# Four of eight k-pairs as seven-product units in alternating order, the fourth sum of weights made by an accumulating DMA

## The chip, the cores and the metric

The kernel runs on one core of a Trainium2 chip, in float32. The metric is the device time of one execution in microseconds (us), as the median of several runs. Engines are called PE (TensorE), VectorE (DVE), ScalarE (ACT), POOL (GpSimd) and SP (SyncE, which issues most DMAs). Each engine works through its own list of instructions in order; semaphores join them.

## The reference

One layer with 256 tokens and a model width of 2048: a feed-forward block at half weight, an mLSTM mixer, a second feed-forward block, a last norm.

```python
def swiglu_ffn(x, g, w_in, w_out):
    a, b = jnp.split(rmsnorm(x, g) @ w_in, 2, axis=-1)
    return (jax.nn.silu(a) * b) @ w_out

def reference(...):
    ...
        h = h + FFN_RESIDUAL_WEIGHT * swiglu_ffn(h, ffn_norm[i, 0], ffn_w_in[i, 0], ffn_w_out[i, 0])
        ...
        h = h + y
        h = h + FFN_RESIDUAL_WEIGHT * swiglu_ffn(h, ffn_norm[i, 1], ffn_w_in[i, 1], ffn_w_out[i, 1])
    return rmsnorm(h, final_norm)
```

`w_in` is 2048 x 11264 (columns of a, then of b), `w_out` 5632 x 2048. The change concerns the product with `w_in` alone, in both feed-forward blocks ("layers" below: i = 0 and 1).

## The kernel before

**Split operands.** Every large product is made of three matmuls: an operand is kept as a high part (a rounded copy made by ScalarE) and a low part (raw minus high, a subtraction on VectorE), and `product` adds hi·hi, hi·lo and lo·hi. One product is 128 tokens x 128 of k x 512 columns.

**Groups and units.** The first 512 columns of a and b go a plain way (the opening of a layer). The other ten column groups (`ffn_in_rest`, on PE) take k in eight pairs: pair k joins the k-blocks k and k + 8. A pair has four weight blocks (two of a, two of b) and two token halves, so eight products. A *plain unit* makes these eight. A *seven-product unit* makes them in Strassen's manner from seven, with sums of token sides (`s_hi`, `s_lo`, made once in a layer) and sums of weight blocks, which are made for each unit: `mix_weights` on VectorE writes four blocks of `mixed` in three steps (blocks 0 and 1; block 2; block 3 = a raw block less block 2). Results stand in seven PSUM banks p1 to p7; at a group's end VectorE's `drain_products`, `drain_left`, `drain_right`, `drain_last` add them up, ScalarE applies silu, `gate_hidden` multiplies, and PE turns the result (`turn_hidden`) for ScalarE's `keep_hidden`.

**Items and slots.** A plain unit needs one set of high and low parts (one *item*, two halves), a seven-product unit two (the straight one with three raw blocks, and the mixed one with four). There are three slots for items, three for raw weights, and one `mixed`. ScalarE may write a half of item n when PE has used that half of item n − 3 (`pair_used`); VectorE follows ScalarE (`pair_high`), PE follows VectorE (`pair_low`). SP loads the raw blocks of unit n when unit n − 3 is done.

**Order.** The order is written out by hand in the `ffn_in` functions of ScalarE and VectorE. Before, units come as plain, seven, plain, seven, plain, seven, plain, plain, and drains of a group stand behind the straight subtraction of the next group's first seven-product unit. VectorE's list for a unit is `mix_weights`, `low_straight`, `low_mixed` twice; ScalarE's is `high_straight`, `high_mixed` twice. POOL has next to nothing to do in this stage.

Of the kernel before, what the change touches and what calls it, by code (L numbers as in the profile page):

```python
# [5 lines left out]
F32 = mybir.dt.float32  # L6
# [6 lines left out]
P = 128  # L13
F_AT = 32
COLS = 512
# [3 lines left out]
UNITS = (("plain", 3), ("seven", 0), ("plain", 4), ("seven", 1), ("plain", 5), ("seven", 2),  # L19
         ("plain", 6), ("plain", 7))  # L20
SEVENS, PLAINS = 3, 5
FIRST_ITEM = (0, 1, 3, 4, 6, 7, 9, 10)
ITEMS = 11
# [4 lines left out]
def trunk_program(nc, x, ffn_norm, ffn_w_in, ffn_w_out, mix_norm, a_w_in, a_b_if, a_head_norm,  # L28
# [54 lines left out]
    with ExitStack() as ctx:  # L83
# [16 lines left out]
        gain_rows = sb("gain_rows", [3 * KD, P])  # L100
        first_rows = sb("first_rows", [KD, P])
# [40 lines left out]
        with ExitStack() as side_place:  # L142
            def sp_(name, shape, dt=F32):
                return side_place.enter_context(nc.sbuf_tensor(name, shape, dt))

            sp_("side_pad", [P, KF, SEQ])
            d_sum = sp_("d_sum", [P, 2, PLAINS, P])
            sp_("side_pad2", [P, 25 * SEQ])
            u_all = sp_("u_all", [P, KD, SEQ])
            s_sum = sp_("s_sum", [P, 4, SEVENS, P])  # L150
# [8 lines left out]
        with ExitStack() as gate_place:  # L159
# [7 lines left out]
            select = gp("select", [HEADS, HEADS, P], F32R)  # L167
        with ExitStack() as end_place:
# [3 lines left out]
        ctx.enter_context(nc.sbuf_tensor("place_fence", [P, 98, SEQ], F32))  # L172
# [38 lines left out]
        mixed_ready = sem("mixed_ready")  # L211
        sides_summed = sem("sides_summed")
# [142 lines left out]
        def _(pool):  # L355
# [10 lines left out]

            pool.wait_ge(pair_used, PAIR_HALVES)
# [30 lines left out]

            pool.wait_ge(pair_used, 2 * PAIR_HALVES)
# [17 lines left out]
        def _(pe):  # L417
# [76 lines left out]
            def plain_unit(i, group, u, k):  # L494
# [3 lines left out]
                first, last = u == 0, u == len(UNITS) - 1  # L498
                done = DRAINS * (GROUPS * i + group)
                if first and group:  # L500
                    pe.wait_ge(drained, done - 2)
                elif first:
                    pe.wait_ge(silu_ready, SILUS[i] + 1)
                pe.wait_ge(pair_low, halves(i, n) + 1)
                for b, kk in enumerate((k, k + HALF_K)):
                    for bank, tok in ((p2, T0), (p4, T1)):
                        mm = product(bank, u_hi[:, kk, tok], u_lo[:, kk, tok], hi[:, b], lo[:, b],
                                     first and b == 0, last and b == 1)
                mm.then_inc(pair_used, 1)
                if first and group:  # L510
                    pe.wait_ge(drained, done)
                elif first and i == 0:
                    pe.wait_ge(gains_ready, 2)
                pe.wait_ge(pair_low, halves(i, n) + 2)
                for b, kk in enumerate((k, k + HALF_K)):
                    mm = product(p5, u_hi[:, kk, T1], u_lo[:, kk, T1], hi[:, 2 + b], lo[:, 2 + b],
                                 first and b == 0, last and b == 1)
                if last:
                    mm.then_inc(right_summed, 1)
                for b in range(2):  # L520
                    mm = product(p3, d_hi[:, b, k - SEVENS], d_lo[:, b, k - SEVENS], hi[:, 2 + b],
                                 lo[:, 2 + b], first and b == 0, last and b == 1)
                mm.then_inc(pair_used, 1)

            def seven_unit(i, group, u, k):
# [3 lines left out]
                first, last = k == 0, k == SEVENS - 1  # L529
                pe.wait_ge(pair_low, halves(i, n) + 2)  # L530
                product(p1, u_hi[:, k, T0], u_lo[:, k, T0], hi[:, 0], lo[:, 0], first, last)
                product(p2, u_hi[:, k + HALF_K, T0], u_lo[:, k + HALF_K, T0], hi[:, 1], lo[:, 1],
                        False, False).then_inc(pair_used, 1)
                product(p3, s_hi[:, 3, k], s_lo[:, 3, k], hi[:, 2], lo[:, 2], False, False)\
                    .then_inc(pair_used, 1)
                hi, lo = hi_slots[(n + 1) % SLOTS], lo_slots[(n + 1) % SLOTS]
                if first and group == 0:
                    pe.wait_ge(tile_ready, R_HID[i] - R_HID1 + 1)
                pe.wait_ge(pair_low, halves(i, n + 1) + 1)
                product(p5, s_hi[:, 0, k], s_lo[:, 0, k], hi[:, 0], lo[:, 0], False, False)  # L540
                product(p7, s_hi[:, 2, k], s_lo[:, 2, k], hi[:, 1], lo[:, 1], first, last)\
                    .then_inc(pair_used, 1)
                pe.wait_ge(pair_low, halves(i, n + 1) + 2)
                product(p6, s_hi[:, 1, k], s_lo[:, 1, k], hi[:, 2], lo[:, 2], first, last)
                product(p4, u_hi[:, k + HALF_K, T1], u_lo[:, k + HALF_K, T1], hi[:, 3], lo[:, 3],
                        False, False).then_inc(pair_used, 1)

            def ffn_in_rest(i):
# [4 lines left out]
                for group in range(GROUPS):  # L553
                    for u, (kind, k) in enumerate(UNITS):
# [4 lines left out]
                        if u == 1 or u == 2:  # L559
                            turn_hidden(i, group, u - 1)  # L560
# [181 lines left out]
        def _(act):  # L742
# [94 lines left out]
            def high_mixed(i, group, u, half):  # L837

                n, s = item(group, u) + 1, SEVENS * (GROUPS * i + group) + UNITS[u][1]
                act.wait_ge(mixed_ready, 3 * s + (3 if half else 1))  # L840
                free(i, n, half)
                at = slice(2 * half, 2 * half + 2)
                nc.scalar.activation(hi_slots[n % SLOTS][:, at], mixed[:, at], ACT.Copy)\  # L843
# [9 lines left out]
            def keep_first(i, group):  # L853

                act.wait_ge(pair_used, halves(i, item(group, 5)) + 1)
# [14 lines left out]
            def ffn_in(i):  # L870
# [10 lines left out]
                for group in range(GROUPS):  # L881
                    if group == 0:
                        high_plain(i, group, 0, 0)
                        high_plain(i, group, 0, 1)
                    high_straight(i, group, 1)
                    high_mixed(i, group, 1, 0)
                    if group:
                        silu(i, group - 1)
                    high_mixed(i, group, 1, 1)
                    high_plain(i, group, 2, 0)  # L890
                    high_plain(i, group, 2, 1)
                    high_straight(i, group, 3)
                    keep_hidden(i, group, 0)
                    high_mixed(i, group, 3, 0)
                    high_mixed(i, group, 3, 1)
                    high_plain(i, group, 4, 0)
                    high_plain(i, group, 4, 1)
                    keep_hidden(i, group, 1)
                    high_straight(i, group, 5)
                    high_mixed(i, group, 5, 0)  # L900
                    high_mixed(i, group, 5, 1)
                    high_plain(i, group, 6, 0)
# [775 lines left out]
```

## Time and profile before

| | |
|---|---|
| Median of 3 runs | 1840.58 us (1840.19 to 1841.08) |
| The profiled execution | 1839.55 us |
| its span, first to last instruction | 1837.5 us |
| PE busy | 1820.7 us (99%) |
| VectorE busy | 1314.6 us (72%) |
| ScalarE busy | 938.8 us (51%) |
| POOL busy | 38.2 us (2%) |
| Mean granted TensorE clock | 0.999 |

Busy shares are means over stages. Matmuls overlap: the listed duration of one is longer than the distance to the next, so the cost of one is read from the starts. The same holds for VectorE and ScalarE, whose instructions follow each other by a little less than their duration. A row of the timeline may merge several instructions (x2) and gives in brackets how long the engine stood idle before, and what released it.

### The profile page before, as it was taken

The page shows a single profiled execution, that of the slowest core. Times are in us where ns is not written, and L with a number is a line of the kernel's source. Part 1 is how long each engine was busy: PE and PEld are TensorE (multiplying, and loading weights), DVE is VectorE, ACT ScalarE, POOL GpSimd, SP SyncE. Part 2 cuts the span into 40 slices and gives each one's busy share as a digit, 9 for nine tenths or more (in the row PEclk, how much of TensorE's full clock was granted, in tenths as well). Part 3 has the DMA queues.
Part 4 walks back from the last instruction along what each step waited for, and adds up shares of the span by engine and source line. Part 5 has one row for each costly group of instructions (what it writes and reads, how often), then busy time and mean ns, then how long its engine had stood idle before and what let it go on. Part 6 is the DMA issues. An engine that isn't in the chain of part 4 may idle for free.

```text
span 1837.5 us, 21636 instructions
## 1 busy us (share of the span) xinstructions
PE 1820.7 (99%) x8228; PEld 1506.1 (82%) x8228; DVE 1314.6 (72%) x1470; ACT 938.8 (51%) x1040; POOL 38.2 (2%) x52
## 2 busy tenths in 40 slices
PE   8999999999999999999999999999999999999998
PEld 6888888888888888888888888888888888888886
DVE  7888888888855554555477757888888888754444
ACT  6555555555654444444445445555555555653442
POOL 0000000000100000000000000000000000000000
PEclk9999999999999999999999999999999999999999
DMA  7666555665556565557645456666665566556664
GB/s 230 222 210 206 196 197 184 197 200 199 178 182 200 190 191 182 166 169 206 192 140 149 160 183 190 211 207 207 204 202 187 184 205 202 194 188 198 194 193 137
DMA packets 180607, 350.68 MB, mean 191 GB/s; under 512 B 10848, under 2 KB 11040, under 8 KB 180256
## 3 DMA queue, kind: packets, MB, share of 16 engines
q1 hardware_dynamic: 179952, 348.17, 59.3%
q0 software_dynamic: 432, 1.18, 0.3%
q8 instruction: 63, 1.03, 0.2%
q14 instruction: 32, 0.26, 0.0%
q10 hardware_dynamic: 128, 0.03, 0.0%
HBM read 347.24 MB, written 2.10 MB: 190 GB/s over the span
## 4 chain that ended last, share of the span: by engine, by line
PE 98%; DVE 1%; ACT 1%; issue 0%; DMA 0%; DVEq 0%; ACTq 0%
PE acc L426 49%; PE acc L490 8%; PE acc L488 8%; PE acc L489 8%; PE aux L490 7%; PE aux L488 7%; PE aux L489 7%; PE aux L483 1%; PE aux L455 1%; PE aux L699 1%; PE aux L649 0%; PE aux L687 0%; DMA h<-in_x_dram 0%; ACT sums L787 0%; ACT u_hi L765 0%
## 5 line engine op out<-in xcount | busy, mean ns | idle before, releaser
L1139 DVE TENSOR_TENSOR w_lo<-raw,w_hi 128x1024 fp32r<-128x1024 f32 x336 | 410.8, 1228 | 330.0 <-ACT w_hi L750 327.5
L750 ACT ACTIVATE w_hi<-raw 128x1024 fp32r<-128x1024 f32 x336 | 354.4, 1059 | 349.7 <-PE acc L426 339.7
L426 PE MATMUL acc<-w_hi,g_hi 128*128 128x512 f32 x704 | 274.9, 390 | 0.0
L426 PE MATMUL acc<-w_hi,g_lo 128*128 128x512 f32 x704 | 274.0, 389 | 0.0
L426 PE MATMUL acc<-w_lo,g_hi 128*128 128x512 f32 x704 | 273.9, 389 | 0.0
L426 PE MATMUL acc<-w_hi,u_hi 128*128 128x512 f32 x512 | 203.9, 398 | 2.8 <-DVE w_lo L1139 2.8
L426 PE MATMUL acc<-w_hi,u_lo 128*128 128x512 f32 x512 | 200.2, 391 | 0.0
L426 PE MATMUL acc<-w_lo,u_hi 128*128 128x512 f32 x512 | 200.2, 391 | 0.0
L1221 DVE TENSOR_TENSOR w_lo<-raw,w_hi 128x1024 fp32r<-128x1024 f32 x112 | 135.2, 1222 | 51.2 <-ACT w_hi L825 51.2
L825 ACT ACTIVATE w_hi<-raw 128x1024 fp32r<-128x1024 f32 x112 | 116.4, 1057 | 87.1 <-PE aux L490 46.1
L426 PEld LDWEIGHTS acc<-w_hi,g_lo 128*128 128x128 f32 x704 | 132.1, 188 | 27.4
L426 PEld LDWEIGHTS acc<-w_lo,g_hi 128*128 128x128 f32 x704 | 132.2, 188 | 27.2
L426 PEld LDWEIGHTS acc<-w_hi,g_hi 128*128 128x128 f32 x704 | 132.2, 188 | 27.3
L488 PE MATMUL acc<-w_hi,u_hi 128*128 128x512 f32 x358 | 140.7, 393 | 0.0
L490 PE MATMUL acc<-w_hi,u_lo 128*128 128x512 f32 x358 | 139.6, 390 | 0.0
L489 PE MATMUL acc<-w_lo,u_hi 128*128 128x512 f32 x358 | 139.4, 389 | 0.0
L426 PEld LDWEIGHTS acc<-w_hi,u_hi 128*128 128x128 f32 x512 | 96.6, 189 | 22.6 <-issue 2.8
L426 PEld LDWEIGHTS acc<-w_hi,u_lo 128*128 128x128 f32 x512 | 96.5, 189 | 20.6
L426 PEld LDWEIGHTS acc<-w_lo,u_hi 128*128 128x128 f32 x512 | 96.7, 189 | 18.9
L1238 DVE TENSOR_TENSOR w_lo<-mixed,w_hi 128x1024 fp32r<-128x1024 f32 x72 | 85.7, 1218 | 1.8 <-ACT w_hi L843 0.2
L843 ACT ACTIVATE w_hi<-mixed 128x1024 fp32r<-128x1024 f32 x72 | 74.5, 1053 | 17.9 <-PE acc L490 17.9
L834 ACT ACTIVATE w_hi<-raw 128x1536 fp32r<-128x1536 f32 x28 | 41.8, 1491 | 75.6 <-PE aux L490 66.8
(227 smaller groups left out, 3231.6 us busy)
## 6 DMA issues: line engine op xcount, KB each, us to landing
raw<-in_ffn_w_in_dram SPq DMA_DIRECT2D x248, 512.0 KB, 4.5
raw<-in_ffn_w_out_dram SPq DMA_DIRECT2D x176, 512.0 KB, 4.6
raw_more<-in_ffn_w_in_dram SPq DMA_DIRECT2D x104, 512.0 KB, 4.5
raw<-in_a_w_in_dram SPq DMA_DIRECT2D x96, 512.0 KB, 4.3
raw<-in_a_w_out_dram SPq DMA_DIRECT2D x32, 512.0 KB, 4.5
h<-in_x_dram SPq DMA_DIRECT2D x4, 512.0 KB, 8.8
final_gain<-in_final_norm_dram POOLq DMA_DIRECT2D x1, 1024.0 KB, 5.3
out_dram<-h SPq DMA_DIRECT2D x1, 1024.0 KB, 3.9
```

The lines of the kernel that those rows point to most:

```text
L426: mm = nc.tensor.matmul(acc[:, TT * (c % 2) + t, :], s[:, k, tok], w[:, ring, kk, :], start=(k == 0 and n == 0), stop=(k == GK * granules ...
L455: mm = nc.tensor.transpose(ps[:, at:at + P], block_, ident[:, :])
L488: nc.tensor.matmul(bank, side_hi, wide_hi, start=start, stop=False)
L489: nc.tensor.matmul(bank, side_hi, wide_lo, start=False, stop=False)
L490: return nc.tensor.matmul(bank, side_lo, wide_hi, start=False, stop=stop)
L750: nc.scalar.activation(w_hi[:, n % RING], raw[:, n % RING], ACT.Copy)\
L825: nc.scalar.activation(hi_slots[n % SLOTS][:, at], raw_slots[unit % SLOTS][:, at], ACT.Copy)\
L834: nc.scalar.activation(hi_slots[n % SLOTS][:, 0:3], raw_slots[unit % SLOTS][:, 0:3], ACT.Copy)\
L843: nc.scalar.activation(hi_slots[n % SLOTS][:, at], mixed[:, at], ACT.Copy)\
L1139: nc.vector.tensor_tensor(w_lo[:, n % RING], raw[:, n % RING], w_hi[:, n % RING].bitcast(F32), ALU.subtract)\
L1221: nc.vector.tensor_tensor(lo_slots[n % SLOTS][:, at], raw_slots[unit % SLOTS][:, at], hi_slots[n % SLOTS][:, at].bitcast(F32), ALU.subtract)\
L1238: nc.vector.tensor_tensor(lo_slots[n % SLOTS][:, at], mixed[:, at], hi_slots[n % SLOTS][:, at].bitcast(F32), ALU.subtract)\
```

## The change

A fourth k-pair becomes a seven-product unit, and the order becomes seven, plain, seven, plain and so on through group after group. The step that made block 3 of `mixed` leaves VectorE. In its place ScalarE writes −(block 2) into block 3 (`negate_mixed`), POOL issues a DMA that adds the raw weight block from DRAM to it (`add_weights`, 256 KB), and block 3 gets a high and low copy of its own (`high_added`, `low_added`); the other three mixed blocks are copied in one instruction of 1536 elements. The products of a seven-product unit's second item are made in the order p5, p7, p6, p4, with p4 alone using block 3. `drain_products` moves into the next group, behind its first straight subtraction. PE's first products of a group wait for `first_kept`, then for the left drain, then for all drains. `gain_rows` and `first_rows` move to shared memory.

```diff
+UNITS = (("seven", 0), ("plain", 4), ("seven", 1), ("plain", 5),
+         ("seven", 2), ("plain", 6), ("seven", 3), ("plain", 7))
+SEVENS, PLAINS = 4, 4
...
+            def add_weights(i):
+                for n in range(GROUPS * SEVENS):
+                    group, k = divmod(n, SEVENS)
+                    at = (group + 1) * COLS
+                    pool.wait_ge(mixed_negated, SEVENS * GROUPS * i + n + 1)
+                    pool.dma_start(mixed[:, 3], w_in[i][:, k + HALF_K, at:at + COLS], accum_op=ALU.add)\
+                        .then_inc(mixed_added, 16)
...
+                if first and group:
+                    pe.wait_ge(first_kept, GROUPS * i + group)
...
+                product(p1, u_hi[:, k, T0], u_lo[:, k, T0], hi[:, 0], lo[:, 0], first, last)
+                if first and group:
+                    pe.wait_ge(drained, done - 2)
+                product(p2, u_hi[:, k + HALF_K, T0], u_lo[:, k + HALF_K, T0], hi[:, 1], lo[:, 1],
+                        first, False).then_inc(pair_used, 1)
                 if first and group:
                     pe.wait_ge(drained, done)
...
+            def negate_mixed(i, group, u):
+
+                s = SEVENS * (GROUPS * i + group) + UNITS[u][1]
+                act.wait_ge(mixed_ready, 2 * s + 2)
+                if s:
+                    pg, pu = (group, u - 2) if u else (group - 1, 6)
+                    act.wait_ge(pair_low, halves(i, item(pg, pu) + 2))
+                nc.scalar.activation(mixed[:, 3], mixed[:, 2], ACT.Copy, scale=-1.0)\
+                    .then_inc(mixed_negated, 1)
...
+            def high_added(i, group, u):
+
+                n, s = item(group, u) + 1, SEVENS * (GROUPS * i + group) + UNITS[u][1]
+                act.wait_ge(mixed_added, 16 * (s + 1))
+                free(i, n, 1)
+                nc.scalar.activation(hi_slots[n % SLOTS][:, 3], mixed[:, 3], ACT.Copy)\
+                    .then_inc(pair_high, 1)
...
-                dve.wait_ge(mixed_ready, 3 * s + 2)
-                nc.vector.tensor_tensor(mixed[:, 3], src[:, 1], mixed[:, 2], ALU.subtract)\
-                    .then_inc(mixed_ready, 1)
```

**ScalarE in mid-group**, one plain unit, one seven-product unit and the next plain unit. `w_hi` is the high part, `mixed` the sums, L840 a copy of a plain half, L849 the straight copy, L859 the negation, L867 the three mixed blocks, L875 the added block (lines of the changed kernel). Before:

```order
L825 ACTIVATE w_hi<-raw 128x1024 [waits pair_used,left_landed1]
L825 ACTIVATE w_hi<-raw 128x1024 [waits pair_used,right_landed1]
L850 ACTIVATE g<-aux 128x512 [waits hidden_turned]
L834 ACTIVATE w_hi<-raw_more 128x1536 [waits right_landed2,pair_used,left_landed2]
L843 ACTIVATE w_hi_more<-mixed 128x1024 [waits pair_used,mixed_ready] x2
```

Now:

```order
L840 ACTIVATE w_hi_more<-raw_more 128x1024 [waits pair_used,left_landed2]
L882 ACTIVATE g<-aux 128x512 [waits hidden_turned]
L840 ACTIVATE w_hi_more<-raw_more 128x1024 [waits pair_used,right_landed2]
L849 ACTIVATE w_hi<-raw 128x1536 [waits right_landed0,pair_used,left_landed0]
L859 ACTIVATE mixed<-mixed 128x512 [waits pair_low,mixed_ready]
L867 ACTIVATE w_hi<-mixed 128x1536 [waits pair_used,mixed_ready]
L875 ACTIVATE w_hi<-mixed 128x512 [waits pair_used,mixed_added]
L840 ACTIVATE w_hi_more<-raw 128x1024 [waits pair_used,left_landed1]
```

The two mixed copies became three instructions, the first of them a negation, the last one waiting for the DMA (`mixed_added`), and the next plain unit's copies stand behind it; `keep_hidden` (g) now stands between a plain unit's halves.

**VectorE at a group's start**, from the straight subtraction of the first seven-product unit to the first plain unit. `tile` and `sums` are written by the drains and the gate. Before:

```order
L1229 TENSOR_TENSOR w_lo_more<-raw_more,w_hi_more 128x1536
L1275 TENSOR_TENSOR tile<-acc,sums 128x1024
L1238 TENSOR_TENSOR w_lo<-mixed,w_hi 128x1024
L1282 TENSOR_TENSOR sums<-aux,sums 128x1024
L1289 TENSOR_TENSOR sums<-aux,sums 128x512
L1238 TENSOR_TENSOR w_lo<-mixed,w_hi 128x1024
L1211 SCALAR_TENSOR_TENSOR tile<-sums,rstd,tile 128x512 x2
L1221 TENSOR_TENSOR w_lo<-raw,w_hi 128x1024 x2
```

Now:

```order
L1263 TENSOR_TENSOR w_lo<-raw_more,w_hi 128x1536
L1304 TENSOR_TENSOR sums<-acc,sums 128x512
L1306 TENSOR_TENSOR sums<-acc,sums 128x512
L1271 TENSOR_TENSOR w_lo<-mixed,w_hi 128x1536
L1313 TENSOR_TENSOR tile<-acc,sums 128x1024
L1320 TENSOR_TENSOR sums<-aux,sums 128x1024
L1327 TENSOR_TENSOR sums<-aux,sums 128x512
L1279 TENSOR_TENSOR w_lo<-mixed,w_hi 128x512
L1244 SCALAR_TENSOR_TENSOR tile<-sums,rstd,tile 128x512 x2
L1255 TENSOR_TENSOR w_lo_more<-raw,w_hi_more 128x1024 x2
```

All five drains now stand between the straight subtraction and the one of the added block.

## Rows read from the trace of the kernel before

**Rows 1.** The page: busy time of PE (part 1), the chain by engine (part 4)

```profile
PE 1820.7 (99%) x8228; PEld 1506.1 (82%) x8228; DVE 1314.6 (72%) x1470; ACT 938.8 (51%) x1040; POOL 38.2 (2%) x52
...
PE 98%; DVE 1%; ACT 1%; issue 0%; DMA 0%; DVEq 0%; ACTq 0%
```

**Rows 2.** Windows, one group: length, busy per engine, clock, DMA share, GB/s

```profile
96.24:138.69 42.45, 42.45 (x193) 35.14 (x192) 37.00 (x36) 23.68 (x25) 0.00 (x0) 1.00 0.60 198
```

**Rows 3.** Timeline (start, duration, engine, line, operation), PE: stage's start, four products, stage's end

```profile
58.95 0.39 PE L488 MATMUL acc<-w_hi,u_hi 128*128 128x512 f32 x1
...
102.08 0.39 PE L488 MATMUL acc<-w_hi_more,u_hi 128*128 128x512 f32 x1
...
102.76 0.39 PE L488 MATMUL acc<-w_hi_more,u_hi 128*128 128x512 f32 x1
...
483.42 0.39 PE L426 MATMUL acc<-w_hi,g_hi 128*128 128x512 f32 x1
```

**Rows 4.** Timeline, VectorE in mid-group: mixing, straight, mixed, then a plain half

```profile
120.03 1.22 DVE L1253 TENSOR_TENSOR mixed<-raw 128x1024 f32<-128x1024 f32 x1
121.28 0.69 DVE L1256 TENSOR_TENSOR mixed<-raw,mixed 128x512 f32<-128x512 f32 x1
122.01 0.69 DVE L1258 TENSOR_TENSOR mixed<-raw,mixed 128x512 f32<-128x512 f32 x1
122.62 1.75 DVE L1229 TENSOR_TENSOR w_lo<-raw,w_hi 128x1536 fp32r<-128x1536 f32 x1
124.29 2.35 DVE L1238 TENSOR_TENSOR w_lo<-mixed,w_hi 128x1024 fp32r<-128x1024 f32 x2
126.84 1.23 DVE L1221 TENSOR_TENSOR w_lo_more<-raw_more,w_hi_more 128x1024 fp32r<-128x1024 f32 x1 [0.20 <-ACT w_hi_more L825]
```

**Rows 5.** Timeline, VectorE: first straight subtraction of the layer; a group's drains and gate

```profile
60.83 1.76 DVE L1229 TENSOR_TENSOR w_lo<-raw,w_hi 128x1536 fp32r<-128x1536 f32 x1 [0.99 <-ACT w_hi L834]
...
92.31 0.68 DVE L1266 TENSOR_TENSOR sums<-acc,sums 128x512 f32<-128x512 f32 x1
93.03 0.69 DVE L1268 TENSOR_TENSOR sums<-acc,sums 128x512 f32<-128x512 f32 x1
...
99.51 1.22 DVE L1275 TENSOR_TENSOR tile<-acc,sums 128x1024 f32<-128x1024 f32 x1
100.65 1.22 DVE L1238 TENSOR_TENSOR w_lo<-mixed,w_hi 128x1024 fp32r<-128x1024 f32 x1
101.78 1.22 DVE L1282 TENSOR_TENSOR sums<-aux,sums 128x1024 f32<-128x1024 f32 x1
103.10 0.69 DVE L1289 TENSOR_TENSOR sums<-aux,sums 128x512 f32<-128x512 f32 x1
103.71 1.22 DVE L1238 TENSOR_TENSOR w_lo<-mixed,w_hi 128x1024 fp32r<-128x1024 f32 x1
104.84 1.41 DVE L1211 SCALAR_TENSOR_TENSOR tile<-sums,rstd,tile 128x512 f32<-128x512 f32 x2
106.17 1.22 DVE L1221 TENSOR_TENSOR w_lo_more<-raw,w_hi_more 128x1024 fp32r<-128x1024 f32 x1
```

**Rows 6.** Timeline, ScalarE: first straight copy of the layer; `keep_hidden`, two copies of 1024 elements

```profile
59.23 1.49 ACT L834 ACTIVATE w_hi<-raw 128x1536 fp32r<-128x1536 f32 x1 [4.40 <-PE acc L426]
...
112.24 0.60 ACT L850 ACTIVATE g<-aux 128x512 f32<-128x512 f32 x1 [1.59 <-PE aux L483]
112.73 2.00 ACT L843 ACTIVATE w_hi<-mixed 128x1024 fp32r<-128x1024 f32 x2
```

**Rows 7.** DMAs issued by POOL: size, median us to landing; below, the gw DMAs' extremes

```profile
gw<-in_a_w_in_dram POOLq DMA_DIRECT2D x8, 16.0 KB, 3.5
gate_bias<-in_a_b_if_dram POOLq DMA_DIRECT2D x1, 0.1 KB, 2.5
final_gain<-in_final_norm_dram POOLq DMA_DIRECT2D x1, 1024.0 KB, 5.3
...
DMA to landing us min/median/max: 3.1/3.5/4.2
```

More of the change, by code:

```diff
@@ L497, in plain_unit @@
                 hi, lo = hi_slots[n % SLOTS], lo_slots[n % SLOTS]
[L498 to L503, printed above, removed]
+                last = u == len(UNITS) - 1
                 pe.wait_ge(pair_low, halves(i, n) + 1)
@@ L507, in plain_unit @@
                         mm = product(bank, u_hi[:, kk, tok], u_lo[:, kk, tok], hi[:, b], lo[:, b],
-                                     first and b == 0, last and b == 1)
+                                     False, last and b == 1)
                 mm.then_inc(pair_used, 1)
[L510 to L513, printed above, removed]
                 pe.wait_ge(pair_low, halves(i, n) + 2)
@@ L516, in plain_unit @@
                     mm = product(p5, u_hi[:, kk, T1], u_lo[:, kk, T1], hi[:, 2 + b], lo[:, 2 + b],
-                                 first and b == 0, last and b == 1)
+                                 False, last and b == 1)
                 if last:
@@ L521, in plain_unit @@
                     mm = product(p3, d_hi[:, b, k - SEVENS], d_lo[:, b, k - SEVENS], hi[:, 2 + b],
-                                 lo[:, 2 + b], first and b == 0, last and b == 1)
+                                 lo[:, 2 + b], False, last and b == 1)
                 mm.then_inc(pair_used, 1)
@@ L881, in ffn_in @@
                 for group in range(GROUPS):
[L882 to L886, printed above, removed]
+                    high_straight(i, group, 0)
+                    negate_mixed(i, group, 0)
+                    high_mixed(i, group, 0)
+                    high_added(i, group, 0)
                     if group:
                         silu(i, group - 1)
-                    high_mixed(i, group, 1, 1)
@@ new lines, in ffn_in @@
+                    keep_hidden(i, group, 0)
+                    high_plain(i, group, 3, 1)
+                    high_straight(i, group, 4)
+                    negate_mixed(i, group, 4)
+                    high_mixed(i, group, 4)
+                    high_added(i, group, 4)
+                    high_plain(i, group, 5, 0)
+                    keep_hidden(i, group, 1)
+                    high_plain(i, group, 5, 1)
+                    high_straight(i, group, 6)
+                    negate_mixed(i, group, 6)
```

176 lines of the change are left out of this document (88 added, 88 removed).

## Prediction

> **What bounds the kernel now.** I read the page's busy times and its chain first, then one group of the first feed-forward layer by windows, then that group's timeline engine by engine, and last the list of DMAs. The chain lies on PE for 98% of the span [rows 1], so only two things can move the time: matmuls taken off PE, and a wait that is put in front of it. One group of the stage that is changed takes 42.45 us, and in it PE is never idle, VectorE works 37.00 us and ScalarE 23.68 us [rows 2]. So VectorE has 5.4 us to spare in a group, and ScalarE 18.8 us. A matmul starts 0.227 us after the last one (three in 0.68 us [rows 3]), although each is listed as 0.39 us: one product (hi·hi, hi·lo, lo·hi) costs 0.68 us of PE. The stage runs from 58.95 to 483.42 us in the first layer, 424.5 us for ten groups [rows 3], and there are two layers. The reader is to see a PE that is full, a VectorE that is nearly full, and rows of VectorE that follow each other with almost no gap [rows 4, 5].
>
> **What is removed.** A plain unit is eight products, a seven-product unit seven. Before, a group was 5·8 + 3·7 = 61 products, after it is 4·8 + 4·7 = 60; the list of PE's instructions shows the same, 60 matmuls fewer in all. That is 20 products of 0.68 us, 13.6 us in two layers. A group on PE would then take 42.45 − 0.68 = 41.77 us, or 10.44 us for each pair of a seven-product and a plain unit. On VectorE the third step of the mixing goes (0.7 us each), but there is one more unit to mix; counted by starts, its work in a group becomes about 38 us, 1 us more than now. By busy time alone everything still fits, on ScalarE too (some 28 us, counted the same way).
>
> **What is added.** The fourth sum of a unit's weights was one VectorE step. It is now a loop through four queues: ScalarE writes the negated sum (`negate_mixed`), POOL waits for it and issues a DMA that adds the weights in, ScalarE waits for its landing in `high_added`, VectorE then makes the low part in `low_added`. Call D the time from POOL's issue to the landing. Everything stands in order: behind `high_added` on ScalarE are the copies of the next plain unit (and `silu`), behind `low_added` on VectorE are the plain unit's subtractions and the next `mix_weights`, and that mixing starts the next DMA. So D lies on a cycle that no buffer shortens, since there is one `mixed` and each engine takes its list in order.
>
> The cycle, from the start of one mixing: 1.25 us to its second step, 0.69 us for that [rows 4]; a hand-off of 0.1 us (a subtraction starts at 60.83 us, after a copy that ended at 59.23 + 1.49 [rows 5, 6]); the negation 0.60 us, taken from a copy of 512 elements [rows 6]; a hand-off to POOL, D, and one back, 0.1 us each. The copy of the added block thus starts at 2.84 + D. From there: 0.49 us until the next copy can start, 1.05 us for the plain unit's first half [rows 6], 0.11 us hand-off, two subtractions of 1.13 us [rows 4], so 3.91 us, and the next mixing starts. The cycle is **6.75 + D**. In two of four pairs `keep_hidden` stands between the plain unit's two copies, which delays the second half: 7.06 + D. Under the DMA VectorE has only two subtractions of 1536 elements, 1.67 us each [rows 4]. PE asks for a pair every 10.44 us, so a pair falls behind as soon as D is over about 3.5 us.
>
> The pair at a group's start is different: the five drains and the gate stand in its list. By starts: mixing 1.86, straight 1.67, `drain_products` 1.33, mixed 1.67, left 1.14, right 1.32, last 0.61, added 0.61, gate 1.33, plain 2.26 us [rows 4, 5], together 13.8 us. There the DMA is hidden (10 us of VectorE lie between the mixing's first step and the added block), but VectorE falls 3.4 us behind PE, and the other three pairs must win that back. They can only if 3·10.44 + 10.44 exceeds 2·7.06 + 6.75 + 13.8 + 3D, that is D under about 2.4 us. This is the point of the whole change: **not the work, but the latency of one DMA.**
>
> **The sum for a layer** when VectorE's list is the bound. Start: the first unit's mixed blocks wait for the opening's last slot, which comes free at 59.23 us [rows 6]; copy 1.49, hand-off 0.11, subtractions 1.67 + 0.61 + 2.26 us, so the second mixing starts at 65.4 us, 6.4 us after the stage began. Then nine group starts of 13.8 = 124.2 us; 30 other pairs, 20·7.06 + 10·6.75 + 30D = 208.7 + 30D. End: PE still needs 4.4 us after the last subtraction (8·0.68 less the 1.0 us by which it started on the first half); and it waits some 1.6 us more for `drain_left`, behind which VectorE has 6.0 us of work. Together 345.3 + 30D, against 424.5 us: the layer changes by **30D − 79.2 us**.
>
> **D** is not in the trace. The rows nearest to it are POOL's own DMAs [rows 7]: 2.5 us for 0.1 KB, 3.1 to 4.2 us (median 3.5) for 16 KB, 5.3 us for 1024 KB. The new one moves 256 KB and also reads what it adds to, which no row shows. Between the medians at 16 and 1024 KB a straight line gives 3.5 + 1.8·240/1008 = 3.9 us. I take 3.9, and for the range 2.5 to 5.3; a gain is not excluded, since at 2.5 us the cycle just fits.
>
> With 3.9 us: 30·3.9 − 79.2 = 37.8 us in a layer, 75.6 us in two. On the profiled execution, 1839.55 us (span 1837.5 us and 2 us around it), that is 1915.2 us; the median of the runs is 1.0 us above that execution, so 1916 us. The price of the trace's ends: D = 2.5 gives −8 us, 3.1 gives +28, 4.2 gives +94, 5.3 gives +160 us.
>
> The Trainium skill, "DMA: Bandwidth & Descriptors" (Anatomy of one DMA — SWDGE (gpsimd) path), gives a GpSimd DMA as about 2.0 us and the bytes over 436 GB/s, an estimate of 2.6 us here, by which the sum would give 1838 us. The rows do not agree with it: it would make 2.04 us of the 16 KB that took 3.1 us at least, and 4.4 us of the 1024 KB that took 5.3 us.
>
> **Edits at no cost.** The p5, p7, p6, p4 products only change their order. At a group's start PE now needs all drains after two products (1.36 us) where it had four; the last drain starts when PE's last plain product ends and takes 0.69 us [rows 5], so 0.5 us is left; without it each group would lose up to 0.7 us. The rows of gains move to another place in memory; no wait is added for it. SP's queue has the same loads in the same number, and the 80 new DMAs stand on POOL's queue, where nothing is queued behind them until the layer ends.
>
> **Rivals.** *The DMA is short and PE stays the bound.* If payload and addition cost nothing over the smallest DMA of POOL (2.5 us [rows 7]) the three pairs win the drains' time back. Then each layer gains ten products less the wait at its start (the mixed blocks are ready at 62.6 us, PE has done three products at 61.0 us): 6.8 − 1.6 = 5.2 us, 10.4 us in all, 1830 us. It decides below D = 2.4 us. For it speaks that VectorE's and ScalarE's busy times fit; against it that all eight 16 KB DMAs took 3.1 us or more.
>
> *No change*: D between 2.58 and 2.70 us, about 1840 us. The page cited above would have it so, at 2.6 us.
>
> *The addition makes the DMA slow*, over the 1024 KB row, since it reads twice and shares the engines with weight loads: at D = 7 us +262 us, 2102 us. Against it: a quarter of that row's bytes.
>
> *The change does not do what it says* is excluded by the list of instructions: 60 matmuls fewer, 40 new DMAs in each layer.
>
> **How the numbers follow.** Forecast (D from 2.7 to 5.3 us) 0.66; long DMA 0.14; short 0.14; no change 0.06. Changes under 0.2% (3.7 us) count as none, about what a measurement of this kernel can tell. So faster 0.14, same 0.06, slower 0.80. The range goes from the floor with PE bound (1830, rounded down to 1829) to D = 5.0 us (1982, rounded up to 1985); some 0.18 is left out above.
>
> **What would show it.** Right: in a group of the changed kernel, ScalarE's added copy idle until the DMA's landing, VectorE idle before `low_added` or before the plain unit that follows, PE idle before plain units and at group starts, groups of 46 to 47 us, and D in the list of DMAs near 4 us. Three more things can be read there singly: the cycle between two mixings (10.7 to 11.0 us), the group-start pair (13.8 us), the stage's start (6.4 us). Wrong: PE without idle time in the groups at 41.8 us each, which means D under 2.4 us, or an idle PE while the DMA has long landed, which would mean that another wait than the DMA's bounds the cycle.

## The result, and the profile after

The changed kernel takes 1961.43 us (median of six runs, 1957.93 to 1963.7) against 1840.73 us (median of six; one took 5542.8 us, the other five 1840.19 to 1841.08): a ratio of 1.0655, with a 95% interval of 1.0641 to 1.067. The forecast of 1916 us had the direction right, and the range to 1985 us held the time; the loss is 120.7 us where 75 were forecast. The profiled execution took 1963.57 us, its span is 1961.8 us.

The page of the changed kernel: busy time (part 1), POOL's DMA queue (part 3), the chain by engine and by line (part 4), the groups behind the landing (part 5) and the new DMA (part 6):

```profile
PE 1870.9 (95%) x8168; PEld 1518.2 (77%) x8168; DVE 1352.4 (69%) x1470; ACT 995.0 (51%) x1140; POOL 106.2 (5%) x132
...
q0 software_dynamic: 11952, 22.16, 7.8%
...
PE 55%; DVE 18%; DMA 12%; issue 7%; ACT 7%; ACTq 0%; DVEq 0%; SPq 0%
PE acc L439 44%; DMA mixed<-in_ffn_w_in_dram 11%; DVE w_lo_more L1255 4%; DVE mixed L1294 4%; ACT w_hi_more L840 4%; DVE mixed L1297 2%; ACT mixed L859 2%; DVE w_lo L1263 2%; PE acc L501 1%; PE acc L502 1%; PE acc L503 1%; PE aux L501 1%; PE aux L503 1%; PE aux L502 1%; DVE sums L1320 1%
...
L875 ACT ACTIVATE w_hi<-mixed 128x512 fp32r<-128x512 f32 x80 | 50.5, 631 | 269.9 <-DMA mixed<-in_ffn_w_in_dram 269.9
L1279 DVE TENSOR_TENSOR w_lo<-mixed,w_hi 128x512 fp32r<-128x512 f32 x80 | 55.2, 690 | 139.5 <-ACT w_hi L875 139.5
...
mixed<-in_ffn_w_in_dram POOLq DMA_DIRECT2D x80, 256.0 KB, 4.3
```

The chain was 98% PE [rows 1]. Now it leaves PE through the two stages and runs round the loop that the change builds: DMA, ScalarE, VectorE, ScalarE's negation, DMA. ScalarE waits 269.9 us for landings and VectorE 139.5 us for the copies behind them. VectorE's busy time hardly moved; it is the order that holds it.

One group by windows (the columns are those of [rows 2]), and PE's waits in the whole run (for what, us in total, times, the longest):

```profile
103.51:151.06 47.55, 44.50 (x186) 35.72 (x185) 38.81 (x37) 26.57 (x30) 3.44 (x4) 0.93 0.66 199
```

```profile
PE acc L501 <- DVE tile L1313: 39.6, 18, 2.4
PE aux L501 <- DVE sums L1327: 15.5, 18, 1.2
PE acc L501 <- DVE w_lo_more L1255: 7.5, 16, 0.5
PE acc L501 <- DVE w_lo L1279: 4.3, 6, 1.6
```

A group lasts 47.55 us where it lasted 42.45 [rows 2]; this one is the shortest of the 18 stretches between the groups' first mixings, which average 48.49 us. So it is, though VectorE has only 38.81 us of work in it and ScalarE 26.57. All four rows of PE's waits are for VectorE, and most stand at the 18 later group starts (two drains, L1313 and L1327): there VectorE is latest, behind the drains in its list.

VectorE's timeline from one mixing to the next, ScalarE's and POOL's rows of the same pair:

```profile
117.49 1.22 DVE L1294 TENSOR_TENSOR mixed<-raw 128x1024 f32<-128x1024 f32 x1
118.74 0.69 DVE L1297 TENSOR_TENSOR mixed<-raw,mixed 128x512 f32<-128x512 f32 x1
119.35 1.75 DVE L1263 TENSOR_TENSOR w_lo<-raw,w_hi 128x1536 fp32r<-128x1536 f32 x1
121.51 1.76 DVE L1271 TENSOR_TENSOR w_lo<-mixed,w_hi 128x1536 fp32r<-128x1536 f32 x1 [0.41 <-ACT w_hi L867]
125.29 0.69 DVE L1279 TENSOR_TENSOR w_lo<-mixed,w_hi 128x512 fp32r<-128x512 f32 x1 [2.02 <-ACT w_hi L875]
126.24 1.23 DVE L1255 TENSOR_TENSOR w_lo_more<-raw_more,w_hi_more 128x1024 fp32r<-128x1024 f32 x1 [0.26 <-ACT w_hi_more L840]
127.67 1.23 DVE L1255 TENSOR_TENSOR w_lo_more<-raw_more,w_hi_more 128x1024 fp32r<-128x1024 f32 x1 [0.20 <-ACT w_hi_more L840]
128.81 1.22 DVE L1294 TENSOR_TENSOR mixed<-raw 128x1024 f32<-128x1024 f32 x1
```

```profile
119.46 0.63 ACT L859 ACTIVATE mixed<-mixed 128x512 f32<-128x512 f32 x1 [2.79 <-DVE mixed L1297]
120.00 1.47 ACT L867 ACTIVATE w_hi<-mixed 128x1536 fp32r<-128x1536 f32 x1
124.62 0.63 ACT L875 ACTIVATE w_hi<-mixed 128x512 fp32r<-128x512 f32 x1 [3.15 <-DMA mixed<-in_ffn_w_in_dram]
```

```profile
120.39 0.86 POOL L375 DMA_DIRECT2D mixed<-in_ffn_w_in_dram  x1 [13.12 <-ACT mixed L859]
```

The loop can be read off the starts: the mixing at 117.49, the negation at 119.46, POOL's issue at 120.39, the copy of the landed block at 124.62, VectorE idle 2.02 us until 125.29, and the next mixing 11.32 us after the last. PE asks for a pair every 10.44 us.

### The profile page after: what moved, and what is told of

It is laid out like the page before. It is cut to its first block, busy times and chain, and to the rows that moved or that the text cites. A ratio compares the mean times of both kernels' runs of the same rounds, so it can differ in the third digit from the quotient of the medians.

```text
span 1961.8 us, 21834 instructions
## 1 busy us (share of the span) xinstructions
PE 1870.9 (95%) x8168; PEld 1518.2 (77%) x8168; DVE 1352.4 (69%) x1470; ACT 995.0 (51%) x1140; POOL 106.2 (5%) x132
## 3 DMA queue, kind: packets, MB, share of 16 engines
q0 software_dynamic: 11952, 22.16, 7.8%
## 4 chain that ended last, share of the span: by engine, by line
PE 55%; DVE 18%; DMA 12%; issue 7%; ACT 7%; ACTq 0%; DVEq 0%; SPq 0%
PE acc L439 44%; DMA mixed<-in_ffn_w_in_dram 11%; DVE w_lo_more L1255 4%; DVE mixed L1294 4%; ACT w_hi_more L840 4%; DVE mixed L1297 2%; ACT mixed L859 2%; DVE w_lo L1263 2%; PE acc L501 1%; PE acc L502 1%; PE acc L503 1%; PE aux L501 1%; PE aux L503 1%; PE aux L502 1%; DVE sums L1320 1%
## 5 line engine op out<-in xcount | busy, mean ns | idle before, releaser
L1172 DVE TENSOR_TENSOR w_lo<-raw,w_hi 128x1024 fp32r<-128x1024 f32 x336 | 409.8, 1226 | 325.2 <-ACT w_hi L765 322.8
L439 PE MATMUL acc<-w_hi,u_hi 128*128 128x512 f32 x512 | 204.1, 399 | 2.8 <-DVE w_lo L1172 2.8
L439 PE MATMUL acc<-w_hi,u_lo 128*128 128x512 f32 x512 | 200.7, 392 | 0.0
L439 PE MATMUL acc<-w_lo,u_hi 128*128 128x512 f32 x512 | 200.4, 391 | 0.0
L875 ACT ACTIVATE w_hi<-mixed 128x512 fp32r<-128x512 f32 x80 | 50.5, 631 | 269.9 <-DMA mixed<-in_ffn_w_in_dram 269.9
L1271 DVE TENSOR_TENSOR w_lo<-mixed,w_hi 128x1536 fp32r<-128x1536 f32 x80 | 140.5, 1756 | 24.9 <-ACT w_hi L867 24.9
L1279 DVE TENSOR_TENSOR w_lo<-mixed,w_hi 128x512 fp32r<-128x512 f32 x80 | 55.2, 690 | 139.5 <-ACT w_hi L875 139.5
L1255 DVE TENSOR_TENSOR w_lo_more<-raw,w_hi_more 128x1024 fp32r<-128x1024 f32 x108 | 129.7, 1223 | 15.9 <-ACT w_hi_more L840 15.9
L501 PE MATMUL acc<-w_hi_more,u_hi 128*128 128x512 f32 x320 | 127.8, 399 | 7.7 <-DVE w_lo_more L1255 7.5
L859 ACT ACTIVATE mixed<-mixed 128x512 f32<-128x512 f32 x80 | 50.7, 633 | 154.1 <-DVE mixed L1297 154.1
L502 PE MATMUL acc<-w_lo_more,u_hi 128*128 128x512 f32 x320 | 125.3, 391 | 0.0
L503 PE MATMUL acc<-w_hi_more,u_lo 128*128 128x512 f32 x320 | 125.2, 391 | 0.0
L867 ACT ACTIVATE w_hi<-mixed 128x1536 fp32r<-128x1536 f32 x80 | 118.0, 1475 | 5.6 <-PE acc L439 5.6
```

What stands on the lines that cost most here:

```text
L439: mm = nc.tensor.matmul(acc[:, TT * (c % 2) + t, :], s[:, k, tok], w[:, ring, kk, :], start=(k == 0 and n == 0), stop=(k == GK * granules ...
L501: nc.tensor.matmul(bank, side_hi, wide_hi, start=start, stop=False)
L502: nc.tensor.matmul(bank, side_hi, wide_lo, start=False, stop=False)
L503: return nc.tensor.matmul(bank, side_lo, wide_hi, start=False, stop=stop)
L859: nc.scalar.activation(mixed[:, 3], mixed[:, 2], ACT.Copy, scale=-1.0)\
L867: nc.scalar.activation(hi_slots[n % SLOTS][:, 0:3], mixed[:, 0:3], ACT.Copy)\
```

## Experiments on the DMA: what it takes, and what the kernel pays for it

Theory: the loss is the DMA's latency in a loop that no buffer shortens. First rival: it is the new order of the units, with or without a DMA. Second: it is the load that the DMA puts on the queues. The first four kernels are the changed kernel with one edit each, one run each; before ran at 1840.53 us beside them. Runs of one kernel with the DMA differ by some us (1957.93 to 1963.7 above), so a difference of 5 us between two of them shows little.

**No DMA.** The copy of the added block waits for the negation alone.

```
-            add_weights(0)
-            add_weights(1)
-                act.wait_ge(mixed_added, 16 * (s + 1))
+                act.wait_ge(mixed_negated, s + 1)
```

> The 80 accumulating DMAs are left out, so the fourth sum lacks its raw block; everything else of the change stands, the order of units, the negation and the waits of the drains too. Theory (the latency of the DMA on VectorE's cycle): with D = 0 the cycle of a pair is under 7 us and PE takes a pair every 10.4 us, so PE is the bound again: 1828 to 1838 us, groups of about 41.8 us, no PE idle in mid-group. Rival A (the new order, with the drains' waits at a group's start and the halved PE clock behind them, is what costs): most of the loss stays, over 1900 us. Rival B (21 MB more traffic slow the weight loads): also near 1830 us; the 16 KB run tells it apart.

1851.75 us. So 109.7 of the 120.7 us are the DMA's, and 11.2 us are not. The first rival, over 1900 us, is out, but the 1828 to 1838 us were missed too: the rest of the change, without its DMA, is slower than before, and 22 us slower than the 1830 us that the prediction gave to a PE that is never held. The longest of PE's waits in the groups names the place, and PE's timeline shows one of them:

```profile
PE aux L499 <- DVE sums L1325: 12.4, 18, 0.7
```

```profile
104.38 0.39 PE L501 MATMUL acc<-w_hi,u_lo 128*128 128x512 f32 x1
105.45 0.50 PE L499 MATMUL aux<-w_hi,s_hi 128*128 128x512 f32 x1 [0.69 <-DVE sums L1325]
105.79 0.39 PE L500 MATMUL aux<-w_lo,s_hi 128*128 128x512 f32 x1
```

At each of 18 group starts PE waits 0.69 us for `drain_last`. By starts this costs more than the 0.69 us that are listed, since a listed matmul overlaps the next: 1.07 and 0.34 us in place of 0.227 twice, 0.96 us in all. So a group lasts 42.77 us (mixing at 95.53 to mixing at 138.30 us) and not 41.77, and 18 of the 22 us stand there. The timeline of VectorE, and then ScalarE's copy for the plain unit just before:

```profile
94.39 1.23 DVE L1253 TENSOR_TENSOR w_lo_more<-raw,w_hi_more 128x1024 fp32r<-128x1024 f32 x1 [1.15 <-ACT w_hi_more L838]
95.53 1.22 DVE L1292 TENSOR_TENSOR mixed<-raw_more 128x1024 f32<-128x1024 f32 x1
...
104.71 0.69 DVE L1325 TENSOR_TENSOR sums<-aux,sums 128x512 f32<-128x512 f32 x1
```

```profile
93.30 1.06 ACT L838 ACTIVATE w_hi_more<-raw 128x1024 fp32r<-128x1024 f32 x1 [1.66 <-PE aux L501]
```

VectorE works from 95.53 to 105.40 us without a gap, and it could not start sooner: its step before waited for ScalarE's copy, and that copy for a slot that PE gave back. VectorE's lead over PE is thus bounded by the slots, and `drain_last` ends 9.9 us after the mixing began.

**A short DMA with the addition**: 32 columns in place of 512 (16 KB). **A plain DMA of full size**: no `accum_op`.

```
-  pool.dma_start(mixed[:, 3], w_in[i][:, k + HALF_K, at:at + COLS], accum_op=ALU.add)
+  pool.dma_start(mixed[:, 3, 0:32], w_in[i][:, k + HALF_K, at:at + 32], accum_op=ALU.add)
...
+  pool.dma_start(mixed[:, 3], w_in[i][:, k + HALF_K, at:at + COLS])
```

> The accumulating DMA adds 32 columns instead of 512 (16 KB instead of 256 KB), so the fourth sum is right in 32 columns only. Theory: the time goes by 60 us for each us of D (30 pairs in each of two layers); if D falls from 4.4 us (median of 4.3, mean 4.4) to between 3.3 and 3.9 us, 1895 to 1930 us. Rival B (traffic): 15/16 of the added traffic is gone, so near 1835 us whatever D is.

> The DMA of 256 KB overwrites the fourth block and does not add, so the fourth sum is only the raw block. Theory: the time follows D; if the addition costs 0.3 to 1.0 us of D, 1900 to 1943 us; if it costs nothing, 1961 us. The row of D and the time must agree by 60 us for each us.

1856.85 us and 1888.86 us, both below what was expected, since D fell further than expected. The rows of the new DMA in the page's list (median to landing last) and POOL's queue: the short one, then the plain one.

```profile
mixed<-in_ffn_w_in_dram POOLq DMA_DIRECT2D x80, 16.0 KB, 2.4
```

```profile
q0 software_dynamic: 6832, 22.16, 3.8%
...
mixed<-in_ffn_w_in_dram POOLq DMA_DIRECT2D x80, 256.0 KB, 3.0
```

With the two ends there are four points on one line of edits:

| D, median | kernel | time, us | step |
|---|---|---|---|
| none | no DMA | 1851.75 | |
| 2.4 us | 16 KB, added | 1856.85 | +5.1 |
| 3.0 us | 256 KB, plain | 1888.86 | +32.0 for 0.6 us |
| 4.3 us | the changed kernel | 1961.43 | +72.6 for 1.3 us |

The first 2.4 us cost some 5 us, no more than such runs differ, every further microsecond 53 to 56 us by the medians. By the mean (POOL's issue to the start of ScalarE's copy, less 0.1 us of hand-off: 2.58, 3.12 and 4.42 us) it is 59 and 56 us. The prediction's loop has a threshold at 2.4 us and a slope of 60 us behind it. That is the latency theory's shape. The plain DMA moves the same 22.16 MB as the accumulating one, so the bytes are not what the last 72.6 us are for; it does less on the queue, though (3.8% against 7.8%).

**Latency added without bytes.** The same 256 KB in two accumulating halves, the second issued after the first has landed.

```
+  for half in range(2):
+      cols = slice(half * COLS // 2, (half + 1) * COLS // 2)
...
+      if half:
+          pool.wait_ge(mixed_added, 16 * (2 * (SEVENS * GROUPS * i + n) + 1))
+      pool.dma_start(mixed[:, 3, cols], w_in[i][:, k + HALF_K, at_:at_ + COLS // 2],
+                     accum_op=ALU.add).then_inc(mixed_added, 16)
```

> The same addition in two DMAs of 256 columns, the second issued when the first has landed. Theory: D becomes the sum of two, some 8 us instead of 4.4, so plus 60 us for each us more: 2160 to 2200 us; at a group's start D no longer hides fully (it does up to about 7 us), which adds up to 20 us. Rival B (traffic): the same bytes, so the same 1961 us.

2201.28 us, 240 us more, and at the top of what was expected. Each half takes 3.6 us in the median. From the first half's issue to the copy it is 7.63 us in the mean (less 0.1), against 4.42: 3.21 us more, at 60 us each 193 us. The 18 group-start pairs, where D was hidden, grow as well, from 14.05 to 16.10 us on average, 37 us in all. That makes 230 of the 240 us. The bytes are the same, and the queue's share is 7.0% of the longer span (7.8% of the shorter one before). Load does not explain 240 us; latency does.

**Off the path.** The DMA stays; in three of four pairs ScalarE and VectorE take the next plain unit ahead of the added block (counts of the semaphores changed to suit).

```
-  high_added(i, group, 2)
   ...
   high_plain(i, group, 3, 1)
+  high_added(i, group, 2)
...
   low_plain(i, group, 3)
+  low_added(i, group, 2)
```

> The DMA stays as it is. In three of four pairs of a group ScalarE's and VectorE's lists take the next plain unit ahead of the added block, so VectorE has 2.3 us more work under the DMA and ScalarE 2 us. Theory: the cycle of such a pair becomes about 4.2 us + D = 8.6 us, under PE's 10.4 us, so PE is the bound: 1828 to 1840 us with D still over 4 us. Rival B (traffic): unchanged, 1961 us.

1868.93 us, ratio 1.0163 (1.0146 to 1.0179). The expected 1828 to 1840 us were missed, but the same 80 DMAs, of 4.1 us in the median, now leave the kernel 17 us over no DMA at all, not 110. This tells order from load directly: **the cost was the place of the wait in two in-order lists.** VectorE's wait for the added block's copy, 139.5 us in the changed kernel, is nearly gone. A group is 43.50 us, and PE's wait at a group's start is the main one left, for `drain_last`. Both waits, and VectorE's list ahead of a group's first mixing:

```profile
DVE w_lo L1282 <- ACT w_hi L878: 5.2, 6, 1.9
...
PE aux L504 <- DVE sums L1330: 20.9, 18, 1.2
```

```profile
138.66 1.23 DVE L1258 TENSOR_TENSOR w_lo_more<-raw,w_hi_more 128x1024 fp32r<-128x1024 f32 x1 [1.02 <-ACT w_hi_more L843]
139.80 0.68 DVE L1282 TENSOR_TENSOR w_lo<-mixed,w_hi 128x512 fp32r<-128x512 f32 x1
140.52 1.23 DVE L1297 TENSOR_TENSOR mixed<-raw 128x1024 f32<-128x1024 f32 x1
```

Most of the 17 us is again order, not the DMA: the added block (L1282) now stands between the plain half that waits for a slot and the group's first mixing, so the drains come 0.7 us later. A group is 0.73 us longer than without a DMA (43.50 against 42.77), 13 us in 18 groups.

**The old order with the new sum.** Before's order and its three seven-product units, the fourth sum by negation and accumulating DMA.

```
-  nc.vector.tensor_tensor(mixed[:, 3], src[:, 1], mixed[:, 2], ALU.subtract)
+  nc.scalar.activation(mixed[:, 3], mixed[:, 2], ACT.Copy, scale=-1.0)   # then POOL's DMA
```

> The kernel before with one part of the change: its three seven-product units get the fourth sum by negation and accumulating DMA; the order of units is the old one. Theory: the cycle from one seven-product unit to the next is 7.4 us + D = 11.8 us against 10.4 us of PE, but behind the third one three plain units follow that contain no DMA (17.7 us of VectorE against 21.5 us of PE), so a group about breaks even: 1838 to 1855 us. Rival B (traffic, 15.7 MB more): three quarters of the loss, 1930 us.

1864.6 us (1853.7 to 1866.92), ratio 1.0117 (1.0083 to 1.0151). Neither the 1838 to 1855 us nor the 1930 us of rival B came. VectorE is relieved (34.73 us in a group, against 37.00 in [rows 2]) and the kernel is still slower: a sum that takes 0.7 us is replaced by a loop of some 5 us. The groups are uneven, 42.1 to 46.8 us, and PE waits a few times for long:

```profile
PE acc L500 <- DVE w_lo L1266: 7.0, 5, 2.7
PE acc L500 <- DVE w_lo_more L1266: 4.9, 4, 3.0
```

Seven of these nine waits follow directly on a DMA that took 5.6 to 7.2 us, where the median is 4.1. So it is mostly the DMA's late landings that reach PE here.

## Experiments on the order: what is left without the DMA

**Four units, the sum on VectorE as before.** No negation, no DMA.

```
+  dve.wait_ge(mixed_ready, 3 * s + 2)
+  nc.vector.tensor_tensor(mixed[:, 3], src[:, 1], mixed[:, 2], ALU.subtract)\
+      .then_inc(mixed_ready, 1)
```

> The four seven-product units in alternating order stay, but the fourth sum is made as before the change, by a third VectorE step (raw block less block 2); no negation, no DMA. Theory: VectorE's list takes 8.8 us for a pair and 14.5 us for the pair at a group's start, 40.9 us in a group against 41.8 us of PE, so PE is the bound with little to spare: 1830 to 1840 us. Rival A (the new order itself costs): over 1880 us.

1865.11 us, ratio 1.0135 (1.0118 to 1.0152): both expectations missed. VectorE works 40.76 us in a group of 43.5, and PE waits 1.2 us at every group start for `drain_last`, which stands 0.7 us deeper in the list:

```profile
PE aux L499 <- DVE sums L1314: 20.9, 18, 1.2
```

**The sum on POOL**, by a subtraction in place of negation and DMA.

```
+  nc.gpsimd.tensor_tensor(mixed[:, 3], raw_slots[unit % SLOTS][:, 1], mixed[:, 2],
+                          ALU.subtract).then_inc(mixed_added, 1)
```

> The order of the changed kernel, and POOL computes the fourth sum itself (raw block less block 2, one subtraction of 512 elements) in place of negation and DMA. Theory: POOL's multiplication of 512 elements took 1.29 us, so the added copy starts 3.4 us after the mixing began instead of 7.2 us, the cycle is 7.3 us, and PE is the bound: 1828 to 1840 us, unless VectorE's and POOL's instructions slow each other (VectorE's list has only 1 us to spare in a group): then up to 1860 us.

1850.68 us, ratio 1.0059 (1.0042 to 1.0075): the time of the kernel without any sum, so the sum itself is hidden, and groups are 42.77 us again. The 1828 to 1840 us were missed, and not for the reason named there, since the groups are no longer than without a sum. It is 111 us faster than the changed kernel, and still 10 us slower than the one before.

**The group start in another order.** On top of the two kernels above and of the one with the plain unit first, VectorE's list there: `drain_left` and `drain_right` ahead of the low part of the mixed blocks, block 0 of that between the drains, blocks 1 and 2 behind `drain_last`.

```
-  low_mixed(i, group, 0)
   drain_left(i, group - 1)
   drain_right(i, group - 1)
+  low_mixed_part(i, group, slice(0, 1)).then_inc(first_low, 1)
   drain_last(i, group - 1)
+  low_mixed_part(i, group, slice(1, 3)).then_inc(pair_low, 1)
```

> The kernel that sums on POOL (1850.7 us), with VectorE's list at a group's start in another order: the two drains of the left bank and of the right sum go ahead of the low part of the mixed blocks, block 0 of that goes between the drains, blocks 1 and 2 behind the last drain. Complete. If the 0.69 us that PE waits at each of the 18 later group starts is the late last drain: that wait goes, groups of 41.8 us (60 products of 0.68 us and four transposes) in place of 42.77, 12 to 18 us less, 1833 to 1838 us, under the kernel before. If something else holds PE there (POOL's slow subtraction, the clock after an idle time): the wait only moves to the mixed blocks' product, 1850 us as it was.

> The kernel with four alternating units and all sums on VectorE (1865.1 us), with the same new order at a group's start. Complete. If the late drain (PE waits 1.2 us at each of 18 group starts) is the whole of its excess: the last drain ends 1.1 us earlier, groups of 42.4 us in place of 43.48, about 1845 us. If VectorE's work itself is too long for the group: the wait returns at the next group, 1860 us or more.

> The accumulating DMA kept, the plain unit ahead of the added block (1868.9 us), with the same new order at a group's start. Complete. If with the DMA out of VectorE's list only the late drain is left (1.2 us at each of 18 group starts): groups of 42.4 us in place of 43.50, about 1848 us, and the DMA's 4 us cost nothing more in the groups. If the DMA's latency still stands in the cycle: 1860 us or more, with VectorE idle before the added block.

1849.13 us (from 1850.68), 1860.31 (from 1865.11) and 1865.72 (from 1868.93). My theory missed in all three: 1.6 to 4.8 us came back where 12 to 21 were expected. The rivals' numbers fit, their reasons only in part. With the DMA kept, VectorE waits for the added block only 6.9 us in the whole run, so the DMA's latency is not what is left there. In the POOL kernel PE's wait for the drain is gone, and this one stands in its place, for the plain unit behind the gate, 0.49 us on average in 18 of 18 group starts:

```profile
PE acc L511 <- DVE w_lo_more L1256: 8.8, 18, 0.5
```

In the other two both waits stand, for the drain 7.2 us (sums on VectorE) and 6.9 us (DMA) in the run, for the plain unit 8.9 and 10.6.

**And the gate moved too**: `gate_hidden` from ahead of `low_plain(i, group, 1)` to behind the next mixing.

```
-  gate_hidden(i, group - 1)
   low_plain(i, group, 1)
   mix_weights(i, group, 2)
+  gate_hidden(i, group - 1)
```

> The kernel that sums on POOL with the new order at a group's start (1849.1 us), and the gate of the hidden chunk moved from ahead of the plain unit's subtractions to behind the next mixing. Complete. In the run before, PE's wait for the late last drain had gone, but it waited 0.5 us at each of 18 group starts for the plain unit's low part, which stands behind 1.3 us of gate in VectorE's list. If order inside VectorE's list is what is left: that wait goes too, groups of 41.8 to 42.2 us, 1834 to 1842 us, at or a little under the kernel before. If the list of a group's start (14.2 us, with PE asking for a pair every 10.44 us) is simply too long for four slots of lead: the wait moves once more, to the mixed blocks of the next pair, and the time stays at 1848 us.

1845.39 us, ratio 1.003 (1.0018 to 1.0041): between the two expectations. The wait moved once more, to the straight blocks of the next pair, and shrank:

```profile
PE aux L511 <- DVE w_lo L1264: 5.3, 18, 0.3
...
PE acc L449 <- DVE tile L1321: 0.9, 2, 0.4
```

A group is 42.42 us, as long as before's 42.45 with one product more. So the product saved per group (0.68 us) is spent on the group start: from mixing to mixing VectorE takes 12.9 us there and, with the gate behind it, 10.4 us for the next pair, 23.3 us where PE takes 20.9 for two pairs; and its lead is bounded by the slots (three, not the four of the text above). What is left over before is mostly outside the groups: the stage, from its first product to its last, is 0.9 us longer per layer (425.2 against 424.2 us), and the stretch behind it 1.8 us longer, of which 0.4 are PE's wait for the last group's drain (L1321). The rest of the 1.8 us was not taken apart. None of the kernels beats the one before. A fourth slot, or drains spread over the group, were not tried.

## The prediction, step by step

- **What bounds it, and the loop: right.** The chain, ScalarE's wait for the landing, VectorE's before `low_added` and PE's at group starts are as foretold. The cycle of a pair was to be 6.75 + D to 7.06 + D; with D = 4.3 that is 11.05 to 11.36, and the starts of the mixings after a group's first pair are 11.32, 11.29 and 10.96 us apart. The group-start pair was to be 13.8 us and is 13.98. Their sum for a group is 34.67 + 3D = 47.6 us; the window shows 47.55. That close a match is luck: the window is the shortest group, and the average is 48.49 us. Groups of 46 to 47 us were forecast; they are longer mostly by D.
- **The threshold: it fits.** 2.4 us was worked out; the 16 KB kernel has D = 2.4 us and loses 5 us to no DMA, and behind it the slope is near the 60 us foretold. No run has a D between none and 2.4 us.
- **D: the term that was mis-sized.** I took 3.9 us, between POOL's 16 KB and 1024 KB rows [rows 7]. It is 4.3 us in the median, up to 6.8; the mean, from POOL's issue to the start of ScalarE's copy less 0.1 us of hand-off, is 4.42. Two errors hide in it that partly cancel. The base was too high: a 16 KB DMA takes 2.4 us here, not the 3.5 of the gw rows, and 256 KB without addition 3.0. The addition was left without a price, and it is 1.3 us. With 4.42 the sum gives 1839.55 + 2·(30·4.42 − 79.2) = 1946.4 us. So of the 48 us between forecast and profiled execution, 31 are D.
- **The remaining 17 us.** The formula gives 345.3 + 30·4.42 = 477.9 us for a stage; from the first product to the first matmul behind the stage it took 483.1 us (60.22 to 543.31) and in the second layer 486.4 (1224.87 to 1711.25). That is 13.7 us. Of it 2.4 are the first layer's start: the second mixing was forecast 6.4 us behind the stage's start and came 8.8 behind it, since 6.5 us passed from the first DMA's issue to the copy behind it. The 18 group-start pairs took 14.05 us on average, not 13.8, which makes 4.4. The other pairs make 7.4: POOL's issue follows the end of the negation by 0.30 us (119.46 + 0.63 to 120.39 in the rows above), where I took 0.1 from VectorE behind ScalarE. The ends were 0.5 us shorter than summed. Outside the stages, 1.3 of the other 3.5 us are the first stage's late start.
- **"Edits at no cost": wrong for the drains.** I left `drain_last` 0.5 us of slack at a group's start, by the last product it must wait for. It is late for another reason, its depth in VectorE's list: without the DMA PE waits 0.69 us there. I had even computed that list (13.8 us, 3.4 us behind PE) and did not ask what it does when the DMA is short. So the rival "short DMA, PE bound" was priced wrongly: 1830 us, and the kernel without DMA took 1852. In this order a gain was not to be had at any D, not even with none; the 0.14 that I gave to faster rested on this.
- **The rivals.** No change at D = 2.6 to 2.7 would by the sum be about 1840; by the runs, between 1856.85 at 2.4 us and 1888.86 at 3.0, it is about 1870. A slow addition: D stayed under 5.3 in the median.

The Trainium skill, "DMA: Bandwidth & Descriptors" (Anatomy of one DMA — SWDGE (gpsimd) path), gives 2.0 us and the bytes over 436 GB/s: 2.04 us for the 16 KB that took 2.4 (with the addition), and 2.6 for the 256 KB that took 3.0 without and 4.3 us with the addition. For the plain DMA it is nearer than the line that I drew; for the accumulating one the measurement decides, and the estimate of 1838 us that hung on it is 123 us off.

## What to carry to other kernels

An engine that reads 69% busy can still be the bound: write down the loop through in-order queues, with its latencies, and hold it against the pace of the engine to be fed. A DMA put where an instruction was needs independent work ahead of its consumer on every queue it passes; moved behind such work, the same DMA left the kernel 17 us over none in place of 110, and most of the 17 was again the place of an instruction. And where work is taken from the bound engine, look at the stretch in which its feeder's list is longest (here the group start): the gain ends there.

## What the chip showed that I had not expected

**The addition.** A DMA of 256 KB issued by POOL landed after 3.0 us plain and 4.3 us accumulating; POOL's issue took 0.54 us and 0.86 us, and its 80 DMAs made 5120 packets more (11952 against 6832 in the queue's row), with twice the share of the engines.

**PE's clock after a wait.** At a group's start of the changed kernel PE is idle for 2.38 us, then 0.67; the matmuls behind the first wait start 0.40 and 0.42 us apart, not 0.227. Timeline of PE, and two windows behind it:

```profile
111.30 0.60 PE L501 MATMUL acc<-w_hi,u_hi 128*128 128x512 f32 x1 [2.38 <-DVE tile L1313]
111.70 0.63 PE L502 MATMUL acc<-w_lo,u_hi 128*128 128x512 f32 x1
112.12 0.63 PE L503 MATMUL acc<-w_hi,u_lo 128*128 128x512 f32 x1
113.43 0.80 PE L501 MATMUL aux<-w_hi,s_hi 128*128 128x512 f32 x1 [0.67 <-DVE sums L1327]
```

```profile
112.00:116.00 4.00, 3.33 (x8) 2.15 (x8) 3.90 (x6) 3.32 (x5) 0.00 (x0) 0.50 0.12 47
116.00:120.00 4.00, 4.00 (x14) 3.14 (x14) 3.97 (x5) 1.22 (x2) 0.00 (x0) 0.70 0.28 72
```

The granted clock is 0.50, the lower of its two levels (1.2 of 2.4 GHz), and comes back within the second window. No cost of it shows here: the group with a mean of 0.93 took 47.55 us, and the next one, at 1.00, 47.80. VectorE works nearly without a pause in both windows (3.90 and 3.97 of 4.00 us) and sets the pace while PE is slow.

**POOL and VectorE take turns.** In the kernel that sums on POOL, VectorE's two subtractions and POOL's:

```profile
110.46 1.75 DVE L1258 TENSOR_TENSOR w_lo<-raw,w_hi 128x1536 fp32r<-128x1536 f32 x1
112.13 2.85 DVE L1266 TENSOR_TENSOR w_lo<-mixed,w_hi 128x1536 fp32r<-128x1536 f32 x1
```

```profile
110.62 2.74 POOL L384 TENSOR_TENSOR mixed<-raw,mixed 128x512 f32<-128x512 f32 x1 [11.22 <-DVE mixed L1292]
```

And POOL's step, 54 of its 80 over the run (duration in ns: least, median, most; the other 26, from another buffer, have the same median):

```profile
L384 POOL TENSOR_TENSOR mixed<-raw,mixed x54: 1297/2740/2749, 56.1 to 1582.2; 128x512 f32<-128x512 f32 x54
```

POOL's step takes 1.30 us at its shortest, here 2.74: it ends at 113.36 us, 1.15 us after VectorE's first subtraction (112.21). VectorE's second starts at 112.13 and takes 1.1 us longer than the first. Each looks held until the other is through, so POOL's 1.3 us are not free beside VectorE, though here they fit behind PE: the kernel is as fast as the one without a sum. The Trainium skill, "SBUF — State Buffer" (SBUF: two separate sides), says that VectorE with two inputs in SBUF and a GpSimd operation that reads SBUF hold their common ports by turns, each for its whole instruction. These rows agree with it.
